# RMSNorm factor by Ln and Exp on ScalarE, scalings in pairs, and row-split first matmul groups

**Profiler page.** The page is one execution under the profiler, slowest core; times in us unless marked ns, Lnnn a source line. Parts: engine busy times, 40 slices in busy tenths (PEclk is TensorE's granted clock), DMA queues, the critical chain, the costliest instruction groups (busy, mean ns, idle before and its releaser), DMA issues.

```text
span 5867.0 us, 99348 instructions; the slowest of 8 cores (5820.6 to 5867.0 us)
## 1 busy us (share of the span) xinstructions
PE 5465.9 (93%) x29782; PEld 2826.7 (48%) x29782; DVE 3833.6 (65%) x5549; ACT 2424.8 (41%) x4402; POOL 2383.8 (41%) x2671
## 2 busy tenths in 40 slices
PE   6989888999999998999999989999999999999998
PEld 3556566454545444545454445454544444444444
DVE  5746656767675766666666666666667584848475
ACT  2524434444444443434343434343435252525343
POOL 3334434344343443434444434343435343434343
PEclk9899999999999999999999999999999999999999
DMA  6446666655544446444444465454545443444443
GB/s 141 83 80 101 115 109 110 119 80 85 81 82 82 82 72 130 79 84 81 84 79 84 76 123 91 73 90 73 90 76 87 91 83 70 79 76 75 74 74 80
DMA packets 154760, 517.41 MB, mean 88 GB/s; under 512 B 17352, under 2 KB 37192, under 8 KB 154122
## 3 DMA queue, kind: packets, MB, share of 16 engines
q0 software_dynamic: 129744, 472.18, 47.7%
q1 hardware_dynamic: 23978, 37.69, 2.3%
q10 hardware_dynamic: 528, 1.18, 0.1%
HBM read 965.36 MB, written 17.75 MB: 168 GB/s over the span
## 4 chain that ended last, share of the span: by engine, by line
PE 77%; DVE 10%; issue 5%; POOL 3%; ACT 3%; DMA 1%; DVEq 0%; ACTq 0%; POOLq 0%; SPq 0%
PE ps L370 77%; DVE m_h L379 3%; DVE union L379 3%; DVE m_rs L469 2%; ACT union L375 2%; POOL union L383 1%; DMA ring<-w_v_r 1%; POOL accb L383 1%; POOL m_yc L383 1%; ACT m_rs L375 1%; DVE m_x L383 0%; DMA m_x<-xT 0%; DVE m_x L379 0%; POOL ring L334 0%; ACT m_yc L375 0%
## 5 line engine op out<-in xcount | busy, mean ns | idle before, releaser
L370 PE MATMUL ps<-m_h,ring 128*128 128x450 bf16 (+12 forms) x17920 | 3366.3, 349 | 76.5 <-DVE union L379 62.1
L370 PEld LDWEIGHTS ps<-m_h,ring 128*128 128x128 bf16 x17920 | 1732.5, 98 | 1686.3 <-issue 177.9
L379 DVE SCALAR_TENSOR_TENSOR union<-ps,cst_t,union 128x448 f32<-128x448 f32 (+7 forms) x3520 | 2252.4, 660 | 305.4 <-ACT union L375 85.8
L383 POOL TENSOR_TENSOR union<-union 128x448 bf16<-128x448 f32 (+15 forms) x1200 | 1452.8, 1211 | 1854.5 <-DVE union L379 993.5
L370 PE MATMUL ps<-union,ring 128*128 128x448 bf16 (+7 forms) x7040 | 1312.5, 349 | 30.9 <-DVE union L379 18.3
L375 ACT ACTIVATE union<-ps,cst_t 128x448 f32<-128x448 f32 (+7 forms) x1760 | 1157.5, 697 | 101.7 <-PE ps L370 95.3
L383 DVE TENSOR_TENSOR m_x<-ps,m_x 128x448 f32<-128x448 f32 (+7 forms) x640 | 372.1, 599 | 1012.1 <-PE ps L370 1012.0
L370 PEld LDWEIGHTS ps<-union,ring 128*128 128x128 bf16 x7040 | 688.6, 98 | 648.0 <-issue 56.5
L375 ACT ACTIVATE union<-union 128x448 f32<-128x448 f32 (+7 forms) x880 | 492.3, 559 | 815.7 <-DVE union L379 684.6
L375 ACT ACTIVATE m_yc<-m_x 128x448 f32<-128x448 f32 (+5 forms) x400 | 214.0, 552 | 1081.0 <-DVE m_x L383 1051.6
L383 POOL TENSOR_TENSOR m_yc<-m_yc 128x448 f32<-128x448 f32 (+5 forms) x300 | 322.2, 1077 | 741.6 <-ACT m_yc L375 735.4
(11 more groups left out here) (62 smaller groups left out, 1024.5 us busy)
## 6 DMA issues: line engine op xcount, KB each, us to landing
ring<-w_up_r POOLq DMA_DIRECT2D x440, 512.0 KB, 6.0
ring<-w_dn_r POOLq DMA_DIRECT2D x220, 512.0 KB, 5.5
ring<-w_in_r POOLq DMA_DIRECT2D x120, 512.0 KB, 8.8
ring<-w_out_r POOLq DMA_DIRECT2D x80, 512.0 KB, 6.5
ring<-w_v_r POOLq DMA_DIRECT2D x40, 512.0 KB, 7.7
m_x<-xT SPq DMA_DIRECT2D x6, 1792.0 KB, 28.9
yT<-m_x SPq DMA_DIRECT2D x6, 1792.0 KB, 15.4
m_x<-xT SPq DMA_DIRECT2D x1, 1928.0 KB, 27.4
```

The costliest lines, as they stand in the source:

```text
L370: ins = e.matmul(o, l_, r, start=sta, stop=sto)
L379: S.op("dve", lambda e: e.scalar_tensor_tensor(out=out, in0=in0, scalar=scalar, in1=in1, op0=op0, op1=op1), reads=reads, writes=writes, re ...
L383: S.op(eng, lambda e: e.tensor_tensor(out=out, in0=in0, in1=in1, op=op), reads=reads, writes=writes, region=region)
```

**Timings so far.**

- time, median of 3 runs: 5867.62 us (5850.75 to 6240.19)
- the profiled execution's own time: 5868.67 us
- its span (slowest core): 5867.0 us
- spans of the eight cores: 5820.6 to 5867.0 us
- granted TensorE clock of the cores, mean: 0.972 to 0.979 of full speed
- TensorE matmul busy: 5465.9 us (93%)
- VectorE, ScalarE, GpSimd busy: 3833.6, 2424.8, 2383.8 us
- chain that ended last: TensorE 77%, VectorE 10%, issue 5%, GpSimd 3%, ScalarE 3%, DMA 1%
- reciprocals on VectorE: 91, 255.6 us
- matmuls of the output projection (from `m_yc`): 468.5 us busy, 39.6 us idle before them
- activation table loads: 41, 1283 ns each

**Reference program.**

```python
def _rmsnorm(x, g):
    xf = x.astype(jnp.float32)
    y = xf * lax.rsqrt(jnp.mean(xf * xf, axis=-1, keepdims=True) + EPS)
    return (y * g.astype(jnp.float32)).astype(x.dtype)
...
    h = _rmsnorm(x, g1)
    z = h @ w_in                                                # (b, T, D_IN)
...
    y_a = _chunk_spatial_gate(u_a, v_a, w_s, b_s)
...
    y_b = _multiscale_pool(p_ext, pos0, w_pool, pool_scale)
...
    y_c = gate_b * _causal_dwconv3(q_ext, w_conv)
    x = x + jnp.concatenate([y_a, y_b, y_c], axis=-1) @ w_out
    h2 = _rmsnorm(x, g2)
    up_ext = jnp.concatenate([ffn_hist, h2 @ w_up], axis=1)     # (b, T+2, 2*D_FF)
    upc = _causal_dwconv3(up_ext, w_fconv) + b_fconv
    g, a = jnp.split(upc, 2, axis=-1)
    x = x + (jax.nn.silu(g) * a) @ w_down
```

**Patch.** The norm factor becomes exp(-ln(mean + eps) / 2), two ScalarE operations in the place of square root and reciprocal. The eight scalings are recorded in four pairs; for the first unit's norm in the mixer the pairs are put 1.5 us of matmul time apart, among the second unit's groups. The first matmul group behind a norm, and the first of the output projection for each unit, is split by rows of its input, each part with its own wait; TensorE no longer waits on its own semaphore. The masks of the spatial weights are applied in two operations instead of 32. At the start the small loads are issued later, and all first norms square by alternating ScalarE and VectorE, with eight accumulating matmuls in place of GpSimd's sum.

```diff
         for s, v in deps.items():
+            if s == eng == "pe":
+                continue
             if waited.get(s, 0) < v:
...
             deferred.append((st["t"] + dt, fn))
+            deferred.sort(key=lambda d_: d_[0])
...
         def prep():
-            for i in range(DEPTH * 4):
-                tt("dve", wsT[:, i, :], wsTf[:, i, :], maskt, ALU.mult, ["i.ws", "i.mk"] + X1, ["wsT"])
-                tt("dve", wsC[:, i, :], wsCf[0:LC, i, :], maskC[0:LC], ALU.mult, ["i.wc", "i.mc"] + X1, ["wsC"])
+            nm = DEPTH * 4
+            tt("dve", wsT[:], wsTf, maskt.rearrange("p (a b) -> p a b", a=1).broadcast_to([128, nm, 128]), ALU.mult,
+               ["i.ws", "i.mk"] + X1, ["wsT"])
+            tt("dve", wsC[:], wsCf[0:LC], maskC[0:LC].rearrange("p (a b) -> p a b", a=1).broadcast_to([LC, nm, LC]),
+               ALU.mult, ["i.wc", "i.mc"] + X1, ["wsC"])
             S.op("dve", lambda e: e.tensor_copy(out=bsh, in_=bsf), reads=["i.bs"] + X1, writes=["bs_h"])
...
-            def end(self, b=None):
-                t, c0, c1, n = self.t, self.c0, self.c1, self.n
-                x = xap(t)
+            def end(self, b=None, step=0):
+                c0, c1, n = self.c0, self.c1, self.n
                 if b is None:
...
                 rs = blks("rs", c0, c1)
-                act(rstd[:, c0:c1], ps[:, b, 0:n], AF.Sqrt, ["ps%d" % b, "cst"], rs, bias=C(O_EPS), scale=1.0 / D)
-                S.op("dve", lambda e: e.reciprocal(out=rstd[:, c0:c1], in_=rstd[:, c0:c1]), reads=rs, writes=rs)
-                for k in range(KC):
+                r = rstd[:, c0:c1]
+                act(r, ps[:, b, 0:n], AF.Ln, ["ps%d" % b, "cst"], rs, bias=C(O_EPS), scale=1.0 / D)
+                act(r, r, AF.Exp, rs, rs, scale=-0.5)
+                for i, p in enumerate(range(0, KC, 2)):
+                    if step:
+                        later(i * step, lambda p=p: self.scale(p, p + 2))
+                    else:
+                        self.scale(p, p + 2)
+
+            def scale(self, ka, kb):
+                t, c0, c1 = self.t, self.c0, self.c1
+                x, rs = xap(t), blks("rs", c0, c1)
+                for k in range(ka, kb):
                     xb = blks("%s.%d" % (t.xn, k), c0, c1)
...
                         self.final(k)
-                if self.final is None and t.last and c1 == t.T:
+                if self.final is None and t.last and c1 == t.T and kb == KC:
                     s0 = t.T - SAMP
...
                 b = next_bank()
+                nm = ["dsq%d.%d" % (k, c0) for k in range(KC)]
                 for k in range(KC):
...
                     if k % 2 == 0:
-                        act(hid[:, k, 0:n], x[:, k, c0:c1], AF.Square, xb, ["dsq%d" % k], region=True)
+                        act(hid[:, k, c0:c1], x[:, k, c0:c1], AF.Square, xb, [nm[k]], region=True)
                     else:
-                        tt("dve", hid[:, k, 0:n], x[:, k, c0:c1], x[:, k, c0:c1], ALU.mult, xb, ["dsq%d" % k], region=True)
-                mm([(ps[:, b, 0:n], ones_b[:], hid[:, k, 0:n], k == 0, k == KC - 1) for k in range(KC)],
-                   ["dsq%d" % k for k in range(KC)] + ["ones"], ["ps%d" % b], region=True)
+                        tt("dve", hid[:, k, c0:c1], x[:, k, c0:c1], x[:, k, c0:c1], ALU.mult, xb, [nm[k]], region=True)
+                mm([(ps[:, b, 0:n], ones_b[:], hid[:, k, c0:c1], k == 0, k == KC - 1) for k in range(KC)],
+                   nm + ["ones"], ["ps%d" % b], region=True)
                 return b
...
                 b = next_bank()
-                mm([(ps[:, b, 0:n], ws[i][1], src[:, k, c0:c1], i == 0, i == len(ks) - 1) for i, k in enumerate(ks)],
-                   sorted(set(w_[0] for w_ in ws)) + kblks(srcname, ks, c0, c1), ["ps%d" % b], region=region)
+                lst = [(ps[:, b, 0:n], ws[i][1], src[:, k, c0:c1], i == 0, i == len(ks) - 1) for i, k in enumerate(ks)]
+                rns = sorted(set(w_[0] for w_ in ws))
+                cuts = [0, 4, 6, 7, 8] if m == 0 and len(ks) == KC else [0, len(ks)]
+                for i, j in zip(cuts, cuts[1:]):
+                    mm(lst[i:j], rns + kblks(srcname, ks[i:j], c0, c1), ["ps%d" % b], region=region)
                 xb = blks("%s.%d" % (t.xn, m), c0, c1)
...
-            def fm_mm(rn_, wv, c0, c1):
+            def fm_mm(rn_, wv, c0, c1, cuts=(0, KC)):
                 n = c1 - c0
                 b = next_bank()
-                mm([(ps[:, b, 0:n], wv[:, k, :], h[:, k, 2 + c0:2 + c1], k == 0, k == KC - 1) for k in range(KC)],
-                   [rn_] + hr(c0, c1), ["ps%d" % b])
+                for i, j in zip(cuts, cuts[1:]):
+                    mm([(ps[:, b, 0:n], wv[:, k, :], h[:, k, 2 + c0:2 + c1], k == 0, k == KC - 1) for k in range(i, j)],
+                       [rn_] + kblks("h", range(i, j), c0, c1), ["ps%d" % b])
                 return b, n
...
                     ensure()
+                    if t.first and l == 0:
+                        S.wait_all("sp", ["pe"])
+                        early2()
                 for s_ in range(3):
...
                         rn_, wv = fw[3 * s_ + j]
-                        b, n = fm_mm(rn_, wv, c0, c1)
+                        b, n = fm_mm(rn_, wv, c0, c1, (0, 4, 6, 8) if s_ == 0 and j == 0 else (0, KC))
                         pb = "ps%d" % b
...
                 if gi == 1:
-                    na.end()
+                    na.end(step=1.5)
                 out_proj(t, l, [(m, gi) for m in range(KC)], wk, ycat, "yc", range(KC), na, nb, side=side, hold=True)
...
                 n = c1 - c0
-                hrd = kblks("h", ALLK, max(c0 - 2, 0), c1) + (["h.hist"] if c0 == 0 else [])
                 banks = []
...
                     banks.append(b)
-                    mm([(ps[:, b, 0:n + 2], wv[:, k, t_, :], h[:, k, c0:c1 + 2], k == 0, k == KC - 1)
-                        for k in range(KC)], [rn_] + hrd, ["ps%d" % b])
+                    cuts = (0, 4, 6, 8) if j == 0 and t_ == 0 else (0, KC)
+                    for ka, kb in zip(cuts, cuts[1:]):
+                        hrd = kblks("h", range(ka, kb), max(c0 - 2, 0), c1) + (["h.hist"] if c0 == 0 else [])
+                        mm([(ps[:, b, 0:n + 2], wv[:, k, t_, :], h[:, k, c0:c1 + 2], k == 0, k == KC - 1)
+                            for k in range(ka, kb)], [rn_] + hrd, ["ps%d" % b])
                 if j == 0 and ui == 0:
...
             xnorm = []
-            act(dum[:], C(O_EPS), AF.Sqrt, [], ["dum"])
+            act(dum[:], C(O_EPS), AF.Ln, [], ["dum"])
...
         pump()
+        S.wait_all("sp", ["xld0_0"])
         dma(x0[:, :, ca:t0.T], xT[:, :, ca:t0.T], "xld0_1", writes=kblks(t0.xn, ALLK, ca, t0.T))
-        early2()
         n0, n1 = [Norm(t0, a, e_, O_G1, "y", 0) for (a, e_) in t0.nranges(0, 0)]
...
         for n_ in (n1, n2):
-            for k in range(KC):
-                n_.sq()
-            later(2.6, n_.end)
+            b_ = n_.direct()
+            later(1.4, lambda n_=n_, b_=b_: n_.end(b_))
         st["lim"] = NSLOT
```

**Predicted.** TensorE, busy 93% of the span, was taken as the bound, with the gain in its waits. Terms of about 100, 40, 30, 15 and 15 us made 200, taken as 170: 5700 us, range 5630 to 5810.

**After the run.** New time over old: 0.960, so faster.

The changed kernel took 5632.16 us where the kernel before took 5867.62: the ratio is 0.960, with a 95% interval of 0.953 to 0.967; executions of either kernel in which a die was held at a lower clock are left out. The slowest core's span in the profiled execution fell from 5867.0 to 5630.6 us, and the mean granted TensorE clock of the cores rose from 0.972 to 0.979 before to 0.986 to 0.990.

The account below looks back on a forecast made before the run.

Parts of the forecast that it names:

- the story at one place: Hand-over from mixer to feed-forward: reciprocal (2.95 us) and eight scalings (4.85 us) delay the second unit's additions; TensorE waits 5.02 us.
- The wait for GpSimd's sum: TensorE's wait for the bf16 sum of squares: about 100 of 166.1 us should go, over 20 mixer-to-feed-forward hand-overs.
- The wait for the feed-forward's evictions: TensorE's wait for feed-forward intermediates from VectorE: 40 of 80.4 us should go, over 20 hand-overs.
- The slow matmuls: The 40 matmuls behind TensorE's hand-over wait: 30 us should go over 20 hand-overs, 1.5 us each.
- The row splits: Row-split first groups recover perhaps 15 of the 39.6 us that the output projection waits for its operands.
- the start: Start-up of the kernel: the change recovers about 15 us.
- The deduction: From a summed gain of 200 us, 170 was taken, as some waits will only move to the next engine.
- The rival: Each of 91 norms loads two tables, 2.6 us on the path, leaving about 5790 us; chance within 2%: 0.26.

**Why the prediction was right, and what it mis-sized.**

The prediction was 5700 us, 5630 to 5810, faster by over 2% at 0.70. The time was 5632: faster, as forecast, but 2 us inside the lower end of the range. That so close a call fell on the right side is luck.

**The main cause.** The norm factor comes earlier: an Exp of 0.58 us on ScalarE stands where a reciprocal of 2.95 us stood on VectorE. The factor stands ahead of a chain in which each engine waits for the next: scalings, residual additions, squares, GpSimd's sum, and the ones matmul, for which TensorE stops. With Sqrt and reciprocal put back alone the kernel took 5754.4 us, so this step is 122 of the gain of 236 us (5867.6 to 5632.2). On core 0, which lost 145 us by it, 66 are a longer wait for GpSimd's sum, 31 a longer wait for the feed-forward's evictions (VectorE empties the PSUM banks that TensorE needs next), 12 other waits, and 33 slower matmuls. The scalings put back in one block cost 28 us (5660.3), whole matmul groups 25 us (5657.2), all three undone together 184, and what was left then gave some 35. The other 17 us lie between two measurements of the kernel before (5867.6, and 5850.7 beside the run with all three undone).

**Every norm, not only the first of the hand-over.** The prediction told the story at one place: the first norm's reciprocal and block of scalings hold up the second unit's additions at the hand-over from mixer to feed-forward. That place is right, but it is not where the reciprocal's whole price is. With the scalings back in one block TensorE waited 3.58 us there, and with the reciprocal back it waited the same 3.58 us; the one cost 28 us and the other 122. The reciprocal delays every norm, so it also lengthens the waits for the sum at the other norms and for the evictions.

**Lateness, not load.** The prediction spoke of the reciprocal as part of a block in VectorE's queue. A run with Ln and Exp whose factor was held back 2.7 us on ScalarE, with VectorE's busy time as in the changed kernel, lengthened two middle layers by 14.9 us, against 11.6 us with the reciprocal (2.4 us of delay). So the delay of the factor explains the cost without the load.

**The wait for GpSimd's sum: right in total, in part by luck.** About 100 us of 166.1 were forecast to go, 5 us at each of 20 hand-overs; on core 0 it fell by 94.9 (170.5 to 75.6). But the 20 hand-overs gave only 57.4 of that, and 37.5 came from waits at other norms, which the sum did not count. At the hand-over GpSimd's chain starts 6 us earlier, as forecast, but ends only 4 us earlier (21.3 to 17.3 us behind the first norm's ones matmul), since its seven additions now take 12.2 us in place of 10.2. So the wait did not nearly vanish: 1.95 us are left of 5.02.

**The wait for the feed-forward's evictions: too large.** 40 of 80.4 us were forecast; it fell by 23 on core 0 (77.6 to 54.5). In the hand-over 1.58 us remain of 2.35: the second norm ends sooner, but TensorE, done with the 40 matmuls behind the ones matmul in 7.76 us in place of 9.55, also reaches the full PSUM banks sooner and gives part of the gain back there.

**The slow matmuls: too small.** 30 us were forecast, 1.5 us for each hand-over. On core 0 TensorE's busy time fell by 44 us (5428.0 to 5384.2). The rows show the price: behind a wait of 1.95 us 40 matmuls of 450 columns took 7.76 us, 194 ns each, at a granted clock of 1.00 (the 2.4 GHz level); behind one of 3.58 us, with the reciprocal put back, they took 9.44, with 2 us among them at a granted clock of 0.50 (the 1.2 GHz level).

**The row splits: too small; the start: too large.** 15 us each were forecast. Whole groups cost 25 us, and the output projection's waits of 39.6 us went altogether. The start brought core 0 only 7 us ahead by its first hand-over. The rest of the 35 us that were left with reciprocal, block and whole groups all back came layer by layer, some 2 us in each of the middle layers, and the prediction had no term for it; TensorE's missing waits on itself are the likely source, not shown alone.

**The deduction: wrong.** From a sum of 200 us the prediction took 30 off, because some waits would only move to the next engine. Some did (the evictions, above), but the full sum, 5667 us, lay nearer to the time. The terms that were too small, and those that it did not have, outweighed the ones that were too large.

**The rival** had Ln and Exp in different activation tables, so that each norm would load two. It didn't happen: there are 41 table loads of 1283 ns before and 41 after. The Trainium skill, page "ScalarE: Activation LUTs", section "Table sets: the hidden batching unit", says that one set holds both exp and ln, so that one load serves the pair; the trace agrees, by that count.

**What to carry to other kernels.**

An operation at the head of a chain through several engines can cost far more than one wait shows. A delay of 2.4 us in every norm factor cost 5.8 us per layer in the middle layers here: 2.6 in the wait for GpSimd's sum, 1.5 in the wait for the evictions, and 1.8 in slower matmuls. So look for the operation that a cross-engine chain starts with, find every place where it stands at the head of such a chain, and price it by the waits at their ends and by the clock behind them, not by the busy time of its engine and not by the one longest wait: two edits that left the same 3.58 us at the hand-over cost 28 and 122 us. What a change gives at one wait can in part return at the next full buffer, and the account of one undisturbed core (waits plus busy time) shows how much.

**What was not expected of the hardware.**

A scaling that runs beside GpSimd can take far longer. In the hand-over of the changed kernel (core 6) one pair took twice its time:

```profile
2462.26 1.27 DVE L382 SCALAR_TENSOR_TENSOR m_h<-m_x,cst_t,m_rs 128x448 bf16<-128x448 f32 x2
...
2463.98 2.71 DVE L382 SCALAR_TENSOR_TENSOR m_h<-m_x,cst_t,m_rs 128x448 bf16<-128x448 f32 x2
...
2465.06 1.14 POOL L386 TENSOR_TENSOR union<-union 128x448 f32<-128x448 f32 x1
```

The pair at 2463.98 overlaps a DMA issue of GpSimd and its addition at 2465.06; the one at 2462.26 is nearly done when GpSimd's chain starts (2463.22). The next residual addition comes late for it, and GpSimd idles 1.89 us in the midst of its chain; this may be part of why passing the additions through between the scalings gave 28 us and no more. Over the run a scaling takes 703 ns on average on core 0 of the changed kernel, and 660 with the scalings back in one block, where the first norm's are done before GpSimd's chain starts. The Trainium skill, page "SBUF — State Buffer", section "Who interferes with whom", says that a VectorE instruction with two SBUF inputs contends with a GpSimd instruction that reads SBUF. A scaling reads x and the factor, and these numbers agree with that; no run here took GpSimd's work away to isolate it.

A granted clock between the two levels also stands in these traces. On cores 6 and 7 of the kernel before, and on no other core, it stood near 0.81 for some 160 us of the first feed-forward: from 140 to 300 us core 7 did 798 matmuls at a granted clock of 0.82 and core 0 893 at 0.98. The 95 matmuls fewer are some 18 us at 0.19 us each, an estimate; without them core 4 (5848.7 us) and not core 7 (5867.0) would have been the slowest of before. No part of the change was shown to cause it or to take it away.
